# Combining two expert rows per token on TensorE, residual rows loaded earlier, overflow pairs nested

## The chip, the cores and the metric

The kernel runs on one core of a Trainium2 chip (trn2). The metric is the device time of one execution in microseconds. A core has TensorE (PE in the profile), VectorE (DVE), ScalarE (ACT), GpSimd (POOL) and SyncE (SP), which run their own instruction streams and meet at semaphores; 16 DMA engines move data between HBM and SBUF. TensorE writes to PSUM, eight banks of 512 fp32 columns in 128 partitions.

## The reference

One layer of a hybrid decoder for 1024 prompt tokens and 8 sample tokens, width 1024: a mixer (mLSTM and convolution), then a mixture of experts, then a final norm. The change touches the last two.

```python
def hier_moe(x, w_grp, b_grp, w_er, b_er, w_gate, w_up, w_down):
    """x: (N, D). Top-1 expert group, then top-2 experts inside that group."""
    ...
    top_v, top_i = lax.top_k(e_sel, TOP_K)
    top_w = jax.nn.softmax(top_v, -1) * p_g
    ...
        hid = jax.nn.silu(jnp.einsum('nd,edf->nef', x, w_gate[sl])) * jnp.einsum('nd,edf->nef', x, w_up[sl])
        out = out + jnp.einsum('nef,efd->nd', hid * combine[:, sl, None], w_down[sl])
    return out
...
    x = x + g2[:, None] * moe
...
# final: rms_norm(x, final_g)
```

There are 32 experts of width 256; each token uses two of them. Everything is fp32.

## The kernel before

The first 690 us compute the mixer; per tile of 128 tokens they store the residual rows (`x2_scratch`) and the normed rows (`h2_scratch`) to HBM. There are nine tiles: eight of 128 prompt tokens and a ninth of the 8 sample tokens.

The router makes a list of 128 token slots for each of the 32 experts (numbered e = 0 to 31). Slots over 128 go to overflow experts (e = 32 and on), which repeat an expert's weights for further tokens. They come in pairs: up to eight pairs, of which the data decides how many (`np_`, a register) run. Each engine walks through eight `If(np_ > r)` blocks, one after the other, each holding the work of two experts.

For expert e: GpSimd gathers 128 rows into `xg` (`gather`, issued at expert e-3), TensorE transposes them (`x_transpose`, L1405), ScalarE and VectorE split rows and gate and up weights into a high and a low part (`xhi`/`xlo`, `ehi`/`elo`), TensorE makes 24 products with them (`gate_up`, L1418), ScalarE and VectorE make `hid`, TensorE transposes it (`hid_transpose`, L1426), ScalarE copies it to `hT`, and TensorE makes the down products (`down`, L1437, 4 matmuls of 128x512), one expert behind. ScalarE and VectorE copy the result to `ysb`, and GpSimd scatters it to `expert_results` in HBM, one row for each token and choice (`scatter`, L1072).

The order on TensorE within `expert(e)`: transposes of e+1, gate and up products of e, down products of e-1, transposes of `hid` of e. VectorE splits three quarters of the weights of e+1 before it makes `hid` of e, so the last real expert also needs a set of weights behind it, the dummy load at L1013, whose values nobody uses.

SyncE issues all weight loads in one order (`moe_loads`, L990): gate and up of e, then down of e-1. There are four buffers for each (`eraw`, `draw`; `NB = 4`), number `(e + 2) % 4`; overflow experts use numbers 2 and 1 alone. A load waits on the count of gate and up products (`gu_ps`) or of down products (`down_ps`) which frees its buffer, and holds up whatever stands behind it in SyncE's order. For the overflow experts `used(e)` is e-3 for e = 32 and e-1 from e = 33 on.

After the last pair TensorE makes the last down products (L1476). Then VectorE waits for all scatters, signals `experts_done` (L1371), and the tail begins. For each tile, SyncE loads two expert rows a token (`y12`, 1 MB, L1032) and the residual rows (`xf`, 0.5 MB, L1016; the first four tiles' are issued ahead of `experts_done`), ScalarE scales the first row by its weight (L1176), VectorE adds the second times its weight (L1387), multiplies by the gate `g2b` (L1388), adds the residual (L1390), ScalarE makes the norm (L1187 to L1189), VectorE scales (L1379), and SyncE stores `of` (L1043). The tiles go 0 to 8, so the sample tile is last.

In the profile some tiles bear other names: `y` is `y12`, `x_scratch` is `x2_scratch`, `h_scratch` is `h2_scratch`, `out` the output.

Of the kernel before, what the change touches and what calls it, by code (L numbers as in the profile page):

```python
# [22 lines left out]
P = 128  # L23
# [81 lines left out]
def build(nc, x_prompt, x_sample, c_prompt, c_sample, C0, n0, m0, cache, w_ada, b_ada, norm1_g, w_in,  # L105
# [6 lines left out]
    order = list(range(NC_ - 1)) + [NC_, NC_ - 1]  # L112
    x2_dram = nc.dram_tensor("x2_scratch", (NTOK, D), F32, kind="Internal").ap()
# [3 lines left out]
    with ExitStack() as ctx:  # L117
# [11 lines left out]
        def after(name):  # L129

            return STEP[name][1]
# [831 lines left out]
        def wb(e):  # L963

            return (e + 2) % NB if e < NE else 2 - e % 2

        def landed(e):

            return e // NB + 1 if e < NE else NE // NB + (e - NE) // 2 + 1

        def used(e):

            return e - NB + 1 if e < NE + 1 else e - 1

        def gate_up_load(sp, e, expert):

            if e >= NB:
                sp.wait_ge(sem("gu_ps"), used(e))
            for i, w in enumerate((w_gate, w_up)):
                sp.dma_start(eraw[:, wb(e), i, :, :], w[bass.ds(expert, 1), :, :].rearrange("o (p k) f -> p (o k) f", p=P))\  # L980
                  .then_inc(sem(f"gu_in{wb(e)}"), 16)

        def down_load(sp, e, expert):

            if e >= NB:
                sp.wait_ge(sem("down_ps"), used(e))
            sp.dma_start(draw[:, wb(e), :, :], w_down[bass.ds(expert, 1), :, :].rearrange("o (p k) f -> p (o k) f", p=P))\
              .then_inc(sem(f"dn_in{wb(e)}"), 16)

        def moe_loads(sp):  # L990
            sp.wait_ge(sem("h2_ready"), NT)
            sp.wait_ge(sem("c_out"), 64)
            gate_up_load(sp, 0, 0)
            for e in range(1, NE):
                gate_up_load(sp, e, e)
                down_load(sp, e - 1, e - 1)
                if e == NB:
                    sp.dma_start(fgb[:, :], final_g.rearrange("(o n) -> o n", o=1).broadcast_to([P, D]))\
                      .then_inc(sem("fg_in"), 16)
            down_load(sp, NE - 1, NE - 1)  # L1000

            sp.wait_ge(step("nov_ready"), after("nov_ready"))
            np_ = sp.value_load(nov[0:1, 0:1], min_val=0, max_val=NOV // 2)
            for r in range(NOV // 2):
                with sp.If(np_ > r):
                    for j in (2 * r, 2 * r + 1):
                        x = sp.value_load(ovx[0:1, j:j + 1], min_val=0, max_val=NE - 1)
                        gate_up_load(sp, NE + j, x)
                        down_load(sp, NE + j, x)

            sp.wait_ge(sem("gu_ps"), np_ * 2 + (NE - 1))
            for i, w in enumerate((w_gate, w_up)):
                sp.dma_start(eraw[:, wb(NE), i, :, :], w[0, :, :].rearrange("(p k) f -> p k f", p=P)).then_inc(sem(f"gu_in{wb(NE)}"), 16)  # L1013
            def x2_load(t):
                b, m = t % FB, rows[t]
                sp.dma_start(xf[0:m, b, :], x2_dram[t * P:t * P + m, :]).then_inc(sem(f"xf_in{b}"), 16)  # L1016
# [8 lines left out]
            for t in range(NT + FB - 1):  # L1025
                if t < NT:
                    b, m = t % FB, rows[t]
                    if t >= FB:
                        sp.wait_ge(sem("of_ready"), t - FB + 1)
                        x2_load(t)  # L1030

                    sp.dma_start(y12[0:m, b, :, :].rearrange("p c n -> p (c n)"),  # L1032
                                 ye_dram[2 * t * P:2 * (t * P + m), :].rearrange("(t c) n -> t (c n)", c=2))\
                      .then_inc(sem(f"y12_in{b}"), 16)
                if t >= FB - 1:
                    y_out(sp, t - FB + 1)
            for s, v in (("out_done", 16 * 4), ("m_out", 32), ("c_out", 64), ("state_out", 32), ("x2_out1", 16 * 4),
                         ("h2_out", 16 * NT), ("y_out0", 16 * 5), ("y_out1", 16 * 4)):
                sp.wait_ge(sem(s), v)

        def y_out(sp, t):
            sp.wait_ge(sem("of_ready"), t + 1)
            sp.dma_start(y_d[t], of[0:rows[t], t % 2, :]).then_inc(sem(f"y_out{t % 2}"), 16)  # L1043

        def moe_pool(pool, chain):
# [5 lines left out]
            def gather(e, b, free):  # L1051

                if free is not None:
# [7 lines left out]
                                        bounds_check=NTOK - 1, oob_is_err=False).then_inc(sem(f"xg_in{b}"), 16)  # L1061

# [30 lines left out]
            for r in range(NOV // 2):  # L1093
                with pool.If(np_ > r):
                    for e in (NE + 2 * r, NE + 2 * r + 1):
                        expert(e, e % 2, 16 * (e // 2 - 1))
# [3 lines left out]
        def moe_act(act, chain):  # L1100
# [60 lines left out]
            for r in range(NOV // 2):  # L1161
                with act.If(np_ > r):
                    for e in (NE + 2 * r, NE + 2 * r + 1):
                        expert(e, e % 2, 16 * (e // 2 - 1))
# [7 lines left out]
            def weighted(t):  # L1172

                b, m = t % FB, rows[t]
                act.wait_ge(sem(f"y12_in{b}"), 16 * (t // FB + 1))
# [3 lines left out]
            weighted(0)  # L1179
            for t in range(NT):  # L1180
                if t + 1 < NT:
                    weighted(t + 1)
                b, m = t % 2, rows[t]
                act.wait_ge(sem("xsum_ready"), t + 1)
                if t >= 2:
                    act.wait_ge(sem(f"y_out{b}"), 16 * (t // 2))
                chain(act.activation(of[0:m, b, :], xf[0:m, t % FB, :], ACT.Square, accum_out=ssq[0:m, b, 0:1]))  # L1187
                chain(act.activation(ssq[0:m, b, 1:2], ssq[0:m, b, 0:1], ACT.Ln, bias=epst[0:m, :], scale=1.0 / D))
                act.activation(ssq[0:m, b, 1:2], ssq[0:m, b, 1:2], ACT.Exp, scale=-0.5).then_inc(sem("rf_ready"), 1)  # L1189

        def moe_dve(dve, chain):
# [169 lines left out]
            for r in range(NOV // 2):  # L1361
                with dve.If(np_ > r):
                    for e in (NE + 2 * r, NE + 2 * r + 1):
                        expert(e, e % 2, 16 * (e // 2 - 1))
# [10 lines left out]
            def scaled(t):  # L1375

                m, b = rows[t], t % 2
                dve.wait_ge(sem("rf_ready"), t + 1)
                dve.scalar_tensor_tensor(out=of[0:m, b, :], in0=xf[0:m, t % FB, :], scalar=ssq[0:m, b, 1:2], in1=fgb[0:m, :],  # L1379
# [3 lines left out]
            for t in range(NT):  # L1383
                b, m = t % FB, rows[t]
                dve.wait_ge(sem("ya_ready"), t + 1)
                ya, yb = y12[0:m, b, 0, :], y12[0:m, b, 1, :]
                chain(dve.scalar_tensor_tensor(out=ya, in0=yb, scalar=wts[0:m, 1, t:t + 1], in1=ya, op0=ALU.mult, op1=ALU.add))  # L1387
                chain(dve.tensor_tensor(ya, ya, g2b[0:m, t // NC_, :], ALU.mult))  # L1388
                dve.wait_ge(sem(f"xf_in{b}"), 16 * (t // FB + 1))
                dve.tensor_tensor(xf[0:m, b, :], xf[0:m, b, :], ya, ALU.add).then_inc(sem("xsum_ready"), 1)  # L1390
                if t:
                    scaled(t - 1)
            scaled(NT - 1)

        def moe_pe(pe):
# [65 lines left out]
            def expert(e, b, rows_in, free):  # L1461
# [3 lines left out]
                down(e - 1, 1 - b, wb(e - 1), 16 * landed(e - 1), free)  # L1465
# [6 lines left out]
            for r in range(NOV // 2):  # L1472
                with pe.If(np_ > r):
                    for e in (NE + 2 * r, NE + 2 * r + 1):
                        expert(e, e % 2, 16 * ((e + 1) // 2 + 1), e - 2)
            down(np_ * 2 + (NE - 1), 1, wb(NE - 1), np_ * 16 + 16 * landed(NE - 1), np_ * 2 + (NE - 2))  # L1476
# [501 lines left out]
```

## Time and profile before

| | us |
|---|---|
| median of 3 runs | 1176.1 (1175.16 to 1180.02) |
| the profiled execution | 1167.33 |
| its span | 1165.6 |
| mean granted TensorE clock | 0.916 |

| engine | busy us | share of the span |
|---|---|---|
| PE | 971.1 | 83% |
| PEld | 738.7 | 63% |
| DVE | 709.7 | 61% |
| ACT | 442.1 | 38% |
| POOL | 169.6 | 15% |

How to read it: times are us unless marked ns. PE is TensorE's matmuls, PEld its weight loads, SPq the DMA issues of SyncE. One fp32 matmul shows as two records. L1437 is line 1437 of the kernel. A chain is the work that ended last, followed back from the end; "issue" in it is time in which the engine waited for nothing that the profile shows. The granted clock is 1.00 at 2.4 GHz and 0.50 at 1.2 GHz. Busy shares are means over stages with different limits.

### The profile page before, as it was taken

How to read it: one execution, taken by the hardware profiler on the slowest of the kernel's cores; microseconds unless marked ns; L12 is line 12 of the kernel's file. 1: busy time of each engine (PE TensorE's matmuls, PEld its weight loads, DVE VectorE, ACT ScalarE, POOL GpSimd, SP SyncE). 2: the span in 40 equal slices, each digit the busy share in tenths (PEclk: the TensorE clock that was granted, in tenths of full speed). 3: DMA queues.
4: the chain of work that ended last, by engine and by line, in shares of the span. 5: the costliest groups of instructions: out<-in, count | busy, mean ns of one | idle time of the engine just before them, and what ended most of it. 6: DMA issues, size and time to landing. Idle time of an engine off the chain costs nothing.

```text
span 1165.6 us, 12765 instructions
## 1 busy us (share of the span) xinstructions
PE 971.1 (83%) x4881; PEld 738.7 (63%) x4881; DVE 709.7 (61%) x983; ACT 442.1 (38%) x672; POOL 169.6 (15%) x245
## 2 busy tenths in 40 slices
PE   4599999999998779999988355999999999998300
PEld 2398979799997575555554244777677777765100
DVE  3530049988999433555644385677676666664268
ACT  4542132322112442422222132555666666554144
POOL 0000000000000000000000004344444444432000
PEclk9799999999999769999999666999999999999755
DMA  7944411111114500211131582999989999846366
GB/s 283 377 177 170 192 37 37 37 37 37 37 37 143 153 1 19 82 63 55 55 110 57 98 343 65 381 353 354 375 345 365 357 367 378 334 175 251 135 265 255
DMA packets 65490, 215.36 MB, mean 185 GB/s; under 512 B 14304, under 2 KB 35440, under 8 KB 47230
## 3 DMA queue, kind: packets, MB, share of 16 engines
q1 hardware_dynamic: 54622, 197.52, 45.5%
q0 software_dynamic: 10800, 16.93, 4.2%
q8 instruction: 43, 0.70, 0.2%
q14 instruction: 25, 0.20, 0.0%
HBM read 202.81 MB, written 34.49 MB: 204 GB/s over the span
## 4 chain that ended last, share of the span: by engine, by line
PE 74%; DVE 11%; DMA 6%; ACT 5%; issue 4%; SPq 1%; DVEq 0%; POOL 0%; POOLq 0%; ACTq 0%
PE ps L1898 24%; PE ps L1418 16%; PE ps L1437 10%; PE ps L851 10%; PE ps L1405 3%; DMA xt<-in_x_prompt 2%; DMA eraw<-in_w_up 2%; DVE elo L1208 1%; PE ps L1865 1%; PE ps L754 1%; PE ps L777 1%; PE ps L794 1%; PE ps L925 1%; DMA out<-caug 1%; DVE y L1387 1%
## 5 line engine op out<-in xcount | busy, mean ns | idle before, releaser
L1208 DVE TENSOR_TENSOR elo<-eraw,ehi 128x1024 fp32r<-128x1024 f32 x148 | 173.7, 1216 | 21.7 <-ACT ehi L1112 21.7
L1112 ACT ACTIVATE ehi<-eraw 128x1024 fp32r<-128x1024 f32 x148 | 143.9, 1049 | 22.4 <-DMA eraw<-in_w_up 22.4
L1807 DVE SCALAR_TENSOR_TENSOR z<-z,wdT 128x1024 f32<-128x1024 f32 x120 | 144.6, 1276 | 0.0
L1437 PE MATMUL ps<-draw,hT 128*128 128x512 f32 x288 | 131.3, 599 | 12.0 <-issue 12.0
L1898 PE MATMUL ps<-hhi,whi 128*128 128x344 f32 x576 | 124.7, 326 | 6.2 <-ACT hhi L1668 3.2
L1898 PE MATMUL ps<-hlo,whi 128*128 128x344 f32 x576 | 123.7, 324 | 0.1
L1898 PE MATMUL ps<-hhi,wlo 128*128 128x344 f32 x576 | 123.6, 323 | 0.0
L1649 ACT ACTIVATE z<-ps 128x1032 f32<-128x1032 f32 x24 | 24.8, 1034 | 215.6 <-PE ps L1898 206.3
L1898 PEld LDWEIGHTS ps<-hhi,whi 128*128 128x128 f32 x576 | 98.3, 191 | 9.2 <-issue 6.0
L1898 PEld LDWEIGHTS ps<-hhi,wlo 128*128 128x128 f32 x576 | 98.7, 191 | 0.0
L1437 PEld LDWEIGHTS ps<-draw,hT 128*128 128x128 f32 x288 | 55.2, 192 | 67.9 <-issue 65.2
L1898 PEld LDWEIGHTS ps<-hlo,whi 128*128 128x128 f32 x576 | 97.4, 191 | 0.8 <-DVE hlo L1778 0.8
L1736 DVE TENSOR_TENSOR wlo<-wraw,whi 128x1024 fp32r<-128x1024 f32 x24 | 29.3, 1222 | 85.5 <-ACT whi L1643 85.4
L1329 DVE TENSOR_TENSOR xlo<-ps,xhi 128x1024 fp32r<-128x1024 f32 x37 | 45.3, 1224 | 54.6 <-ACT xhi L1116 54.6
L1418 PE MATMUL ps<-ehi,xhi 128*128 128x512 f32 x288 | 76.9, 410 | 0.0
L1047 POOL IOTA ioti<- 128x128 int32 x1 | 0.2, 239 | 497.7 <-DVE marks L1194 497.7
L1418 PE MATMUL ps<-ehi,xlo 128*128 128x512 f32 x288 | 71.2, 389 | 0.0
L1418 PE MATMUL ps<-elo,xhi 128*128 128x512 f32 x288 | 71.1, 389 | 0.0
L1072 POOL DMA_INDIRECT expert_results<-ysb,scur x36 | 60.9, 1693 | 8.0 <-issue 8.0
L1418 PEld LDWEIGHTS ps<-ehi,xlo 128*128 128x128 f32 x288 | 54.1, 188 | 11.3
L1418 PEld LDWEIGHTS ps<-elo,xhi 128*128 128x128 f32 x288 | 54.1, 188 | 11.2
L1342 DVE COPY ysb<-ps 128x512 f32<-128x512 f32 x36 | 24.8, 689 | 58.7 <-PE ps L1437 58.7
(368 smaller groups left out, 1417.3 us busy)
## 6 DMA issues: line engine op xcount, KB each, us to landing
eraw<-in_w_gate SPq DMA_DIRECT2D x37, 1024.0 KB, 6.7
eraw<-in_w_up SPq DMA_DIRECT2D x37, 1024.0 KB, 9.2
draw<-in_w_down SPq DMA_DIRECT2D x36, 1024.0 KB, 9.4
wada<-in_w_ada SPq DMA_DIRECT2D x24, 1024.0 KB, 9.7
wraw<-in_w_in SPq DMA_DIRECT2D x12, 1024.0 KB, 5.3
y<-expert_results SPq DMA_DIRECT2D x8, 1024.0 KB, 7.8
xt<-in_x_prompt SPq DMA_DIRECT2D x8, 512.0 KB, 6.0
wout<-in_w_out SPq DMA_DIRECT2D x1, 4096.0 KB, 15.8
```

Of the source, the lines that this page charges most:

```text
L851: mm = pe.matmul(ps[:, YB + a, :], lhs, wout[:, k, a * 512:(a + 1) * 512], start=(k == 0), stop=(k == KD - 1))
L1072: pool.indirect_dma_start(out=ye_dram, in_=ysb[:, b, :], in_offset=None, out_offset=bass.IndirectOffsetOnAxis(ap=scur[:, b, :], axis=0), b ...
L1112: act.activation(ehi[:, b, :, k, :], eraw[:, wb(e), :, k, :], ACT.Copy).then_inc(sem("ehi_ready"), 1)
L1208: dve.tensor_tensor(elo[:, wb(e), :, k, :], eraw[:, wb(e), :, k, :], ehi[:, b, :, k, :].bitcast(F32), ALU.subtract)\
L1329: dve.tensor_tensor(xlo[:, b, :, :], ps[:, 0:2, :].rearrange("p a (k n) -> p (a k) n", k=4), xhi[:, b, :, :].bitcast(F32), ALU.subtract).t ...
L1342: dve.tensor_copy(ysb[:, b, 512:D], ps[:, 5 + 2 * b, :]).then_inc(sem("y_dve"), 1)
L1405: mm = pe.transpose(ps[:, k // 4, (k % 4) * P:(k % 4 + 1) * P], xg[:, b, k * P:(k + 1) * P], ident[:, :])
L1418: mm = pe.matmul(ps[:, 2, :], x[:, b, k, :], w[:, at, :, k, :], start=(i + k == 0), stop=(i == 2 and k == KD - 1))
L1437: mm = pe.matmul(ps[:, 4 + 2 * b + a, :], hT[:, j, :], draw[:, at, j, a * 512:(a + 1) * 512], start=(j == 0), stop=(j == 1))
L1736: dve.tensor_tensor(wlo[:, u, :, block], wraw[:, u, :, block], whi[:, j % 2, :, :].bitcast(F32), ALU.subtract)\
L1807: dve.scalar_tensor_tensor(out=z[:, GB0 + b, PAD:SC], in0=z[:, U0 + b, w:w + T], scalar=wdT[:, b, w:w + 1], in1=z[:, GB0 + b, PAD:SC], op0 ...
L1898: mm = pe.matmul(ps[0:n, bank + c, 0:TW], w(k), h[:, k, c * TW:(c + 1) * TW], start=first, stop=last)
```

## The change

- Tail: TensorE combines the two expert rows of a token. For every tile and choice GpSimd makes a diagonal matrix of the weights (`dg`, identity times weight, 18 of 128x128), once, during expert 16. In the tail TensorE multiplies `dg` by `y12`, 4 matmuls of 512 columns a tile into two of eight PSUM banks (so four tiles in turn), VectorE multiplies the sum by `g2b` in place in PSUM, adds it to the residual rows, and scales after ScalarE's norm as before. ScalarE's weighting and VectorE's weighted sum are gone.
- The sample tile goes first (`last`). `of` has four buffers for two.
- Residual rows: all nine tiles have places of their own (`xa` for tiles 0 to 3, freed `draw` buffers for the rest), and SyncE issues their loads right after the last weight loads, ahead of `experts_done`.
- Overflow: each pair's `If` stands inside the one before it, on all five engines. The gate and up weights of overflow experts go through all four buffers, the down weights through two as before. SyncE's order for a pair becomes: down of the first, gate and up of the second, down of the second, gate and up of the next pair's first. The last of these serves as the dummy load.

```diff
+    last = [NC_] + list(range(NC_))
...
+        xa = sb(st2, "xa", [P, 4, D])
+        dg = sb(st2, "dg", [P, NT, 2, P])
...
+        def xrow(t):
+            return xa[:, t, :] if t < 4 else draw[:, (0, 3, 2)[t // 2 - 2], t % 2, :]
...
-        xf = sb(st3, "xf", [P, FB, D])
         y12 = sb(st3, "y12", [P, FB, 2, D])
-        of = sb(st3, "of", [P, 2, D])
+        of = sb(st3, "of", [P, FB, D])
...
         def wb(e):
+            return (e + 2) % NB
+
+        def db(e):
             return (e + 2) % NB if e < NE else 2 - e % 2
...
         def gate_up_load(sp, e, expert):
             if e >= NB:
-                sp.wait_ge(sem("gu_ps"), used(e))
+                sp.wait_ge(sem("gu_ps"), e - NB + 1)
...
         def down_load(sp, e, expert):
             if e >= NB:
-                sp.wait_ge(sem("down_ps"), used(e))
...
+                sp.wait_ge(sem("down_ps"), e - NB + 1 if e < NE + 1 else e - 1)
...
+        def overflow(eng, np_, pair):
+            with ExitStack() as inner:
+                for r in range(NOV // 2):
+                    inner.enter_context(eng.If(np_ > r))
+                    pair(r)
...
-            for r in range(NOV // 2):
-                with sp.If(np_ > r):
-                    for j in (2 * r, 2 * r + 1):
-                        x = sp.value_load(ovx[0:1, j:j + 1], min_val=0, max_val=NE - 1)
-                        gate_up_load(sp, NE + j, x)
-                        down_load(sp, NE + j, x)
-
-            sp.wait_ge(sem("gu_ps"), np_ * 2 + (NE - 1))
-            for i, w in enumerate((w_gate, w_up)):
-                sp.dma_start(eraw[:, wb(NE), i, :, :], w[0, :, :]...
...
+            def pair(r):
+                x = further(2 * r)
+                down_load(sp, NE + 2 * r, x)
+                x = further(2 * r + 1)
+                gate_up_load(sp, NE + 2 * r + 1, x)
+                down_load(sp, NE + 2 * r + 1, x)
+                gate_up_load(sp, NE + 2 * r + 2, further(2 * r + 2))
+
+            gate_up_load(sp, NE, further(0))
+            overflow(sp, np_, pair)
...
-            sp.wait_ge(sem("gu_ps"), np_ * 2 + NE)
-            sp.wait_ge(sem("elo_ready"), np_ * (2 * EC) + EC * (NE + 1))
-            for t in range(FB):
-                x2_load(t)
+            sp.wait_ge(sem("down_ps"), NE - 1)
+            for t in range(NT):
+                m = rows[t]
+                if t == NC_:
+                    sp.wait_ge(sem("down_ps"), np_ * 2 + (NE - 1))
+                sp.dma_start(xrow(t)[0:m, :], x2_dram[t * P:t * P + m, :]).then_inc(sem("xf_in"), 16)
...
+            def y12_load(j):
+                t, b = last[j], j % FB
+                m = rows[t]
+                if j >= FB:
+                    sp.wait_ge(sem("yc_ps"), j - FB + 1)
...
+            for j in range(FB):
+                y12_load(j)
+            for j in range(NT + 1):
+                if j + FB < NT:
+                    y12_load(j + FB)
+                if j:
+                    y_out(j - 1)
...
+            def diagonals():
+                pool.wait_ge(step("nov_ready"), after("nov_ready"))
+                for t in range(NT):
+                    for c in range(2):
+                        pool.tensor_scalar(dg[:, t, c, :], ident[:, :], wts[:, c, t:t + 1], None, ALU.mult)\
+                            .then_inc(sem("dg_ready"), 1)
...
                 expert(e, e % 2, 16 * (e // 2 - 1) if e >= 4 else None)
+                if e == NE // 2:
+                    diagonals()
...
-                act.activation(y12[0:m, b, 0, :], y12[0:m, b, 0, :], ACT.Copy, scale=wts[0:m, 0, t:t + 1])\
-                   .then_inc(sem("ya_ready"), 1)
...
-                chain(dve.scalar_tensor_tensor(out=ya, in0=yb, scalar=wts[0:m, 1, t:t + 1], in1=ya, op0=ALU.mult, op1=ALU.add))
-                chain(dve.tensor_tensor(ya, ya, g2b[0:m, t // NC_, :], ALU.mult))
...
+                y = ps[0:m, 2 * b:2 * b + 2, :].rearrange("p b n -> p (b n)")
+                dve.wait_ge(sem("yc_ps"), j + 1)
+                chain(dve.tensor_tensor(y, y, g2b[0:m, t // NC_, :], ALU.mult))
+                dve.tensor_tensor(xrow(t)[0:m, :], xrow(t)[0:m, :], y, ALU.add).then_inc(sem("xsum_ready"), 1)
...
+            pe.wait_ge(sem("dg_ready"), 2 * NT)
+            for j, t in enumerate(last):
+                m, b = rows[t], j % FB
+                pe.wait_ge(sem(f"y12_in{b}"), 16 * (j // FB + 1))
...
+                if j >= FB:
+                    pe.wait_ge(sem("xsum_ready"), j - FB + 1)
+                for a in range(2):
+                    for c in range(2):
+                        mm = pe.matmul(ps[0:m, 2 * b + a, :], dg[0:m, t, c, 0:m], y12[0:m, b, c, a * 512:(a + 1) * 512],
+                                       start=(c == 0), stop=(c == 1))
+                mm.then_inc(sem("yc_ps"), 1)
```

## Rows read from the trace of the kernel before

**Rows 1.** The page, busy time of each engine, share of the span and instructions
```profile
PE 971.1 (83%) x4881; PEld 738.7 (63%) x4881; DVE 709.7 (61%) x983; ACT 442.1 (38%) x672; POOL 169.6 (15%) x245
```

**Rows 2.** Windows: busy us (count) per engine, granted clock, DMA share, GB/s
```profile
1026.00:1036.00 10.00, 10.00 (x44) 7.08 (x43) 6.98 (x7) 6.07 (x9) 4.57 (x6) 1.00 0.41 136
...
1130.00:1140.00 10.00, 0.00 (x0) 0.00 (x0) 9.86 (x9) 4.61 (x10) 0.00 (x0) 0.50 1.00 383
1140.00:1150.00 10.00, 0.00 (x0) 0.00 (x0) 9.85 (x9) 5.42 (x10) 0.00 (x0) 0.50 1.01 415
```

**Rows 3.** Timeline of SyncE's DMA issues: start, us, engine, line, transfer
```profile
1031.97 0.33 SPq L980 DMA_DIRECT2D eraw<-in_w_gate  x1
...
1045.25 0.33 SPq L987 DMA_DIRECT2D draw<-in_w_down  x1
1046.42 0.33 SPq L980 DMA_DIRECT2D eraw<-in_w_gate  x1
...
1072.85 0.33 SPq L987 DMA_DIRECT2D draw<-in_w_down  x1
1074.65 0.35 SPq L1013 DMA_DIRECT2D eraw<-in_w_gate  x1
```

**Rows 4.** The chain that ended last, in order of time: start, us, what
```profile
1046.85 9.16 DMA eraw<-in_w_up
...
1069.39 3.45 PE ps L1437 x8
1075.06 8.53 DMA eraw<-in_w_up
...
1088.76 0.70 PE ps L1426 x2
...
1090.46 11.04 issue
1101.50 5.50 PE ps L1437 x8
...
1112.11 4.73 DMA y<-expert_results
```

**Rows 5.** DMA view, 1000 to 1089, then 1089 to 1102: packets, MB, share
```profile
q8 instruction: 3, 0.05, 0.2%
...
q8 instruction: 4, 0.07, 1.8%
```

**Rows 6.** Timeline of TensorE: start, us, operation, count, idle before it
```profile
1045.87 0.44 PE L1426 MATMUL ps<-ident,hid 128*128 128x128 f32 x2 [0.65 <-DVE hid L1335]
...
1103.34 0.34 PEld L1437 LDWEIGHTS ps<-draw,hT 128*128 128x128 f32 x1 [0.52 <-issue]
```

**Rows 7.** Groups of the tail (busy us, mean ns), and timeline of its end
```profile
L1387 DVE SCALAR_TENSOR_TENSOR y<-y,wts 128x1024 f32<-128x1024 f32 x8 | 10.2, 1281 | 6.1 <-ACT y L1176 6.1
L1379 DVE SCALAR_TENSOR_TENSOR of<-xf,ssq,fgb 128x1024 f32<-128x1024 f32 x8 | 10.2, 1276 | 0.0
...
L1390 DVE TENSOR_TENSOR xf<-xf,y 128x1024 f32<-128x1024 f32 x8 | 9.8, 1225 | 0.3
...
1160.25 1.06 ACT L1187 ACTIVATE of<-xf 8x1024 f32<-8x1024 f32 x1 [3.16 <-DVE xf L1390]
...
1161.99 1.27 DVE L1379 SCALAR_TENSOR_TENSOR of<-xf,ssq,fgb 8x1024 f32<-8x1024 f32 x1 [0.58 <-ACT ssq L1189]
```

**Rows 8.** Groups of the whole span: the output projection's product in PSUM
```profile
L630 DVE TENSOR_TENSOR ps<-ps,bcv 128x1024 f32<-128x1024 f32 x8 | 9.8, 1224 | 5.7 <-PE ps L851 5.7
```

**Rows 9.** The line L1043, the tail's nine stores: issue to landing
```profile
DMA to landing us min/median/max: 2.6/3.4/5.0
```

**Rows 10.** GpSimd: L1071 (ns min/median/max), a 128x128 operation, gathers from 1000 (landing)
```profile
L1071 POOL TENSOR_TENSOR passed<-ones x36: 183/1127/1147, 738.7 to 1107.9; 1x1 f32<-1x1 f32 x36
...
L1589 POOL TENSOR_SCALAR_AFFINE_SELECT ident<-ident 128x128 f32<-128x128 f32 x1 | 0.3, 285 | 0.2 <-POOL ones L1585 0.2
...
xg<-h_scratch,gcur POOLq DMA_INDIRECT x5, 5.3
```

More of the change, by code:

```diff
@@ L1090, in moe_pool @@
                 expert(e, e % 2, 16 * (e // 2 - 1) if e >= 4 else None)
+                if e == NE // 2:
+                    diagonals()
             pool.wait_ge(step("nov_ready"), after("nov_ready"))
             np_ = pool.value_load(nov[0:1, 0:1], min_val=0, max_val=NOV // 2)
[L1093 to L1096, printed above, removed]
+            overflow(pool, np_, lambda r: [expert(e, e % 2, 16 * (e // 2 - 1)) for e in (NE + 2 * r, NE + 2 * r + 1)])
             for b in range(2):
@@ L1160, in moe_act @@
             np_ = act.value_load(nov[0:1, 0:1], min_val=0, max_val=NOV // 2)
[L1161 to L1164, printed above, removed]
+            overflow(act, np_, lambda r: [expert(e, e % 2, 16 * (e // 2 - 1)) for e in (NE + 2 * r, NE + 2 * r + 1)])
             t_copy(np_ * 2 + (NE - 1))
@@ L1170, in moe_act @@
             act.preload_act_table_set(LNEXP)
-            def weighted(t):
-                b, m = t % FB, rows[t]
-                act.wait_ge(sem(f"y12_in{b}"), 16 * (t // FB + 1))
-                act.activation(y12[0:m, b, 0, :], y12[0:m, b, 0, :], ACT.Copy, scale=wts[0:m, 0, t:t + 1])\
-                   .then_inc(sem("ya_ready"), 1)
[L1179 to L1189, printed above, removed]
+            for j, t in enumerate(last):
+                b, m = j % FB, rows[t]
+                act.wait_ge(sem("xsum_ready"), j + 1)
+                if j >= FB:
+                    act.wait_ge(sem(f"y_out{b}"), 16 * (j // FB))
+                chain(act.activation(of[0:m, b, :], xrow(t)[0:m, :], ACT.Square, accum_out=ssq[0:m, j % 2, 0:1]))
+                chain(act.activation(ssq[0:m, j % 2, 1:2], ssq[0:m, j % 2, 0:1], ACT.Ln, bias=epst[0:m, :], scale=1.0 / D))
+                act.activation(ssq[0:m, j % 2, 1:2], ssq[0:m, j % 2, 1:2], ACT.Exp, scale=-0.5).then_inc(sem("rf_ready"), 1)
         def moe_dve(dve, chain):
@@ L1360, in moe_dve @@
             np_ = dve.value_load(nov[0:1, 0:1], min_val=0, max_val=NOV // 2)
[L1361 to L1364, printed above, removed]
+            overflow(dve, np_, lambda r: [expert(e, e % 2, 16 * (e // 2 - 1)) for e in (NE + 2 * r, NE + 2 * r + 1)])
             for b in range(2):
@@ L1464, in expert @@
                 gate_up(e, b)
-                down(e - 1, 1 - b, wb(e - 1), 16 * landed(e - 1), free)
+                down(e - 1, 1 - b, db(e - 1), 16 * down_landed(e - 1), free)
                 hid_transpose(e)
@@ L1471, in moe_pe @@
             np_ = pe.value_load(nov[0:1, 0:1], min_val=0, max_val=NOV // 2)
[L1472 to L1476, printed above, removed]
+            overflow(pe, np_, lambda r: [expert(e, e % 2, 16 * ((e + 1) // 2 + 1), e - 2) for e in (NE + 2 * r, NE + 2 * r + 1)])
+            down(np_ * 2 + (NE - 1), 1, db(NE - 1), np_ * 16 + 16 * down_landed(NE - 1), np_ * 2 + (NE - 2))
+            pe.wait_ge(sem("dg_ready"), 2 * NT)
+            for j, t in enumerate(last):
+                m, b = rows[t], j % FB
+                pe.wait_ge(sem(f"y12_in{b}"), 16 * (j // FB + 1))
+                if j == 0:
+                    pe.wait_ge(sem("y_act"), np_ * 2 + NE)
+                    pe.wait_ge(sem("y_dve"), np_ * 2 + NE)
+                if j >= FB:
+                    pe.wait_ge(sem("xsum_ready"), j - FB + 1)
[4 more added lines that the diff above has]
+                mm.then_inc(sem("yc_ps"), 1)
         block = ctx.enter_context(nc.Block())
```

58 lines of the change are left out of this document (23 added, 35 removed).

## The prediction, made before the changed kernel ran

> **What bounds the kernel now.** I began with the page, whose busy times give TensorE 83% of the span [rows 1]. That average hides stages with different limits, so I cut the end into windows [rows 2]. Up to expert 31 TensorE is full: 10.00 us busy in 10.00, at the granted clock 1.00, one expert per 10.0 us. The change touches only what comes later, so I read three more views of that stretch: the SyncE queue [rows 3], the chain of waits [rows 4], and the DMA view by stretches [rows 5].
>
> Counting backwards from the last gate and up products, experts 32 to 35 are the overflow experts, so np_ is 2 and six of the eight overflow pairs are skipped. Three things are late after expert 32. First, expert 34's weights: issued at 1046.42, landed 9.16 us later, a stall of some 6 us. Second, the weights of the 36th, unused expert, which VectorE splits ahead of the last hidden product: issued from 1074.65, landed 8.53 us after 1075.06 [rows 3, 4]. Third, 11.04 us of "issue" between the last copy-outs and the last down products at 1101.50 [rows 4]. From 1089 to 1102 TensorE's instruction queue fetched 4 blocks, 0.07 MB; in the 89 us before it, 3 [rows 5]. The last transposes start at 1088.76 and the down products at 1101.50: 12.7 us, in which TensorE's program holds nothing but six failing Ifs, each jumping over a body of two experts.
>
> The tail runs from experts_done (1112.0) to 1165.6. VectorE does four full-width operations per token tile (weighted sum, product, sum, scaling; [rows 7]), and TensorE nothing. The DMA engines are full in its middle at 383 and 415 GB/s [rows 2]: each tile moves 1 MB of expert rows, 0.5 MB of residual rows and 0.5 MB out.
>
> **Nesting.** The first failing If (r = 2) now leaves all pairs at once. 12.7 us for 4 fetched blocks is 3.2 us each. I take one block for the one jump: down products 3.2 us after the transposes, a gain of 9.5 us. Bounds: the target is in reach and costs next to nothing (gain 12, taken back to 11.5 by hT, which must still be copied), or a block already on its way comes first, two of them (gain 6.3). I take one block because the six bodies together span the four blocks fetched, and a single jump needs only the block it lands in. The other engines crossed the same six Ifs with nothing of theirs in the chain, so nothing is gained there. Here the Trainium skill speaks against the change: "Advanced Engine Details and Errata", Control Flow Timing, gives a compare-and-branch about 108 ns. By it, six Ifs are an estimated 0.65 us and nesting saves half a microsecond; its "Runtime: NRT & Kernel Launch", Instruction fetch mechanics, has a taken branch to a target outside the fetched part wait for a DMA. The fetched blocks [rows 5] fit the second; the first is rival 1.
>
> **Gate and up weights in four buffers.** Expert 33's load no longer waits for expert 31's products: it was issued at 1031.97 [rows 3] and will follow expert 32's down load, which goes out three experts (30 us) ahead of expert 33's at 1045.25: near 1016.4. It cost TensorE a rest of 0.65 us [rows 6], and that does not reach further, because of what comes next. Expert 34's load has a free buffer some 20 us before it is issued, but in SyncE's order it stands behind expert 33's down load, which still waits for down products 31 and so is issued at 1045.25, as now [rows 3]. So it is issued at 1046.4 again, and the 6 us stall stays. The same holds for expert 35 behind down load 34. The load of the 36th came 1.8 us after down load 35 (1072.85 to 1074.65); six Ifs and a wait lay between. Down load to gate load is 1.17 us elsewhere (1045.25 to 1046.42), so 0.6 to 0.7 us is gained. That carries to the last hidden product, for which these weights are the late arrival: -0.7.
>
> **Residual rows early.** Nine loads, 4.2 MB, at about 1075 to 1080, behind the 36th expert's weights in the same queue, to buffers that are free; the ninth waits for down products 34, one expert after those at 1069.39 [rows 4], so near 1083. They have until about 1110, and at 383 GB/s need 11 us. Before, 2 MB of them moved in the tail. The queue is served largely in order: of four tile loads issued together at 1112.11 the first landed after 4.73 us [rows 4], where an even share of 4 MB at 383 GB/s would be 11. So I take no delay of the weights; bounds 0 and +5 (half of the 4.2 MB going between). They also lie beside the scatter of expert 34, as 2 MB did before.
>
> **Diagonals.** 18 GpSimd operations of 128x128 once, during expert 16. The nearest operation of that size takes 285 ns, but GpSimd's one-element operation beside VectorE's subtraction takes 1127 ns by median against 183 free [rows 10]. So 5 us if free, 20 us if each is held. GpSimd is busy 4.6 us of 10 [rows 2], and a gather is issued two experts, some 20 us, ahead of its transposes and lands 5.3 us later [rows 10], with its issue some 7. So 13 us of delay costs nothing; 15 to 20 would cost up to 7, once. VectorE's wait for rows of an expert cannot be hurt otherwise. I take 10 us of GpSimd time and zero cost: with six holds of 1.1 us and twelve free.
>
> **The tail, from experts_done.** Removed: ScalarE's weighting of one row (beside VectorE's work) and VectorE's weighted sum (L1387, 1.28 us). Added: 4 matmuls a tile, of the form and size of a down product. The eight records of one take 3.45 us at full clock [rows 4]; at 1.2 GHz a record starts every 0.86 us (0.34 after a rest of 0.52, [rows 6]), 6.84 a tile. The last down products began after 12 us of rest at the low clock, rose underway, and took 5.50 [rows 4]. TensorE rests here some 8 us before tile one, so I take 5.5 for it and 3.45 for the rest (bounds 3.45 and 6.84 for the first).
>
> The sample tile comes first: 64 KB, nearest row 2.6 us for 32 KB [rows 9]. TensorE starts at 2.7 and is done at 8.2; the next tile at 11.65 (its load is in by 5.1). VectorE now has three operations a tile: a product in place in PSUM, which exists in the output projection at 1.224 [rows 8], the sum 1.225 and the scaling 1.276 [rows 7]: 3.7. (Before, the product in SBUF took as long as the sum.) Since 3.45 is under 3.7 VectorE sets the pace from there. Tile 9 starts at 11.7 + 7 x 3.7 = 37.6, its sum is ready at 40.0, ScalarE's norm takes 1.75 (1160.25 to 1161.99, [rows 7]) and the scaling 1.3: 43.1. Before it was 1163.26 - 1112.02 = 51.2. Gain 8.1. DMA: 1 MB in and 0.5 MB out, 1.57 MB a tile, is 3.8 to 4.1 us at the rates of [rows 2]. That is above 3.7, with four tiles of lead: 0 to 3 us more, I take 0. The last store is now 512 KB instead of 32: median 3.4 against 2.3 for the small one (1163.3 to the end): +1.2.
>
> **Sum.** -9.5 - 0.7 - 8.1 + 1.2 = -17.1. The span of 1165.6 becomes 1148.5. The profiled execution took 1167.3 in all, 1.7 round its span; the median of the runs is 1176.1, 8.8 above it, and I take that offset as unchanged: 1159.0.
>
> **The rivals.** (1) The 11 us are not the skipped bodies but something that the last down products wait for: then nesting gives nothing. For it speaks that the trace calls it only "issue"; against it, the 4 blocks and that hT, the weights and the freed banks were all there by 1090.5. -7.6: 1168.5. Chance 0.10.
> (2) TensorE stays at 1.2 GHz through the tail, as its bursts there are separated by waits for VectorE and for loads, and becomes the bound: 2.7 + 9 x 6.84 + 5.5 = 69.8 against 51.2, so +18.6, and the whole is +9.6: 1185.7, slower. It decides from 5.8 us a tile on, where the tail eats what the others bring. Against it: TensorE would be busy 3.45 of 3.7, and in the expert stage a rest of 0.65 us [rows 6] cost it nothing; it was after 12 us of rest that it began at the low clock [rows 4, 6]. The Trainium skill, "TensorE: Matmul & The Clock Gate", on psum-queue depth-cycling, tells of such a fall with 512-column matmuls that cycle through banks with short pauses; the trace of before has no such stretch to weigh it. Chance 0.08.
> (3) Transfers bind: the tail runs at 4.1 us a tile (+3) and the residual rows hold back the 36th expert's weights (+5): 1167. Chance 0.12.
>
> **How the numbers follow.** The forecast has 0.60; the last 0.10 is for what I don't see (held diagonals, two blocks together with a cold tile), a fifth of it slower. Range: down to 1152 (an early clock, -2, the jump free, -2, and 3 for the rest), up to 1170 (rivals 1 and 3). Half a per cent, 5.9 us, is about what a measurement can tell: faster means under 1170.2. Faster: 0.60 + 0.08 of rival 1 + 0.09 of rival 3 + 0.05 = 0.82; slower 0.08 + 0.01 = 0.09; same 0.09.
>
> **What would show it.** The transposes of expert 35 to its down products in about 3 us, one or two instruction blocks there instead of four. Expert 34's weights still landing near 1056. The 36th landing at 1083 with the residual loads behind it. In the tail: granted clock 1.00 after tile one, no VectorE line with the weighted sum, a tile in 3.7 us, releaser of VectorE's product not TensorE. GpSimd's 18 products within 15 us and no gap on TensorE near 880 to 900. Wrong if the gap before the last down products stays, if the clock in the tail is 0.50, or if the tail's loads arrive later than TensorE asks.

## The result, and the profile after

| | median us | runs |
|---|---|---|
| before | 1173.59 | 12 (1165.66 to 1180.02) |
| after | 1167.49 | 12 (1158.13 to 1169.93) |
| ratio | 0.9951 | 95% interval 0.993 to 0.9972 |

The change brings 6.1 us, about a third of the 17.1 forecast. The interval lies below 1, so the gain is real; it is about the half per cent that I had called measurable. The profiled executions, 1167.33 before and 1166.67 after, differ by only 0.7 us. The page after (busy time of each engine):

```profile
span 1164.9 us, 12894 instructions
...
PE 1015.6 (87%) x4953; PEld 760.8 (65%) x4953; DVE 698.6 (60%) x974; ACT 432.3 (37%) x663; POOL 186.0 (16%) x263
```

TensorE works 44.5 us more than in [rows 1], VectorE 11 us less. The chain after, in order of time (start, us, what), answers to [rows 4]:

```profile
903.86 9.61 DMA expert_results<-ysb,scur
...
1053.70 10.51 DMA eraw<-in_w_up
...
1083.49 9.84 DMA eraw<-in_w_up
...
1098.50 0.70 PE ps L1444 x2
...
1100.19 4.33 issue
1104.52 5.63 PE ps L1455 x8
...
1111.74 3.25 DMA expert_results<-ysb,scur
1115.28 2.48 DMA y<-expert_results
1117.85 12.68 PE ps L1504 x16
```

Three things stand here. A scatter of 9.6 us has entered the chain in the middle of the experts. The weights of experts 34 and 36 are as late as before. From the last transposes to the last down products it is now 6.02 us (1098.50 to 1104.52), where it was 12.74.

**Where the time went.** The first profile of before was an early one. In the timeline of TensorE (start, us, operation, count) its first down products stand 4.5 us earlier than in a second profile of the same kernel, which took 1175.27 in all (span 1173.5). First that second profile, in a fence of its own, then the first:

```profile
736.10 3.60 PE L1437 MATMUL ps<-draw,hT 128*128 128x512 f32 x8
```

```profile
731.63 3.59 PE L1437 MATMUL ps<-draw,hT 128*128 128x512 f32 x8
```

Nothing that the change touches runs before that point. The second profile is the better partner, near the median of 1173.6. Against it, stretch by stretch between the starts of down products:

| stretch | before, second profile | after | difference |
|---|---|---|---|
| start to down products 0 | 736.1 | 734.4 | -1.7 |
| down 0 to 31 | 310.0 | 314.2 | +4.2 |
| 31 to 32 | 11.2 | 10.0 | -1.2 |
| 32 to 33 (expert 34's weights) | 18.4 | 19.8 | +1.4 |
| 33 to 34 | 10.0 | 10.0 | 0 |
| 34 to 35 (36th weights, failing Ifs) | 23.8 | 16.2 | -7.6 |
| 35 to experts_done | 10.7 | 10.8 | +0.1 |
| experts_done to the end | 53.3 | 49.6 | -3.7 |

The sum is -8.5, of which 1.7 lies ahead of the change: -6.8 for the change, close to the 6.1 of the medians. Rows of one or two us in this table are no more than what two profiles of one kernel differ by: in the first profile of before, 32 to 33 took 16.7 us and 34 to 35 took 22.3, and against it the change is worth only 3.4 us from down products 0 on.

### The profile page after: what moved, and what is told of

Read it like the earlier page. It is cut to its first block, busy times and chain, and to the rows that moved or that the text cites. A ratio compares the mean times of both kernels' runs of the same rounds, so it can differ in the third digit from the quotient of the medians.

```text
span 1164.9 us, 12894 instructions
## 1 busy us (share of the span) xinstructions
PE 1015.6 (87%) x4953; PEld 760.8 (65%) x4953; DVE 698.6 (60%) x974; ACT 432.3 (37%) x663; POOL 186.0 (16%) x263
## 4 chain that ended last, share of the span: by engine, by line
PE 73%; DVE 10%; DMA 7%; ACT 4%; issue 3%; POOL 2%; SPq 1%; POOLq 0%; DVEq 0%; ACTq 0%
PE ps L1928 25%; PE ps L1436 14%; PE ps L857 10%; PE ps L1455 9%; PE ps L1423 3%; DMA eraw<-in_w_up 2%; DMA xt<-in_x_prompt 2%; DVE elo L1228 2%; POOL dg L1094 1%; PE ps L1895 1%; PE ps L931 1%; DMA expert_results<-ysb,scur 1%; PE ps L783 1%; PE ps L1504 1%; PE ps L760 1%
## 5 line engine op out<-in xcount | busy, mean ns | idle before, releaser
L1436 PEld LDWEIGHTS ps<-elo,xhi 128*128 128x128 f32 x288 | 54.1, 188 | 11.2
L1436 PEld LDWEIGHTS ps<-ehi,xhi 128*128 128x128 f32 x288 | 54.4, 199 | 10.4
```

What stands on the lines that cost most here:

```text
L1436: mm = pe.matmul(ps[:, 2, :], x[:, b, k, :], w[:, at, :, k, :], start=(i + k == 0), stop=(i == 2 and k == KD - 1))
```

## The experiments

All times are medians beside runs of the kernel before on the same chip (1173.7, 1172.7 and 1173.0 us in the three groups). "The changed kernel" is the one with the whole change, 1167.5 in its own twelve runs. Where two kernels lie only 2 to 5 us apart their intervals touch or overlap, and the reading goes by the traces.

**The kernel before, once more.**

> The kernel before once more, for a second profile. Theory A: its first profiled execution (1167.3) was early by some 3 us already where the experts start: there the down products of expert 4 came at 731.6, in six profiles of kernels with the same code up to there at 733.9 to 735.2. Then this profile has them near 734.5 and a total near 1173. Rival B: the first profile is typical and the medians differ for another reason; then they stand at 731.6 again.

It took 1175.27, and the down products in question stand at 736.10 (they are those of expert 0; the text on record calls them expert 4's by mistake). This is one more execution, a little later than Theory A had it, and it agrees with A and not with B: the first profile was early, and an offset between profile and median that is taken as fixed mixes this in.

**Diagonals, all at once or two per expert.**

```diff
-                if e == NE // 2:
-                    diagonals()
+                diagonals(e - NE // 2)
```

Each call now makes the two products of one tile.

> The changed kernel, with the 18 diagonals made two per expert (experts 16 to 24) in place of all 18 at once. Theory A: the unbroken 14.85 us on GpSimd held back two gathers and a scatter, so that down products 18 and 19 lie 14.19 us apart instead of 10.00, and 4.2 us went there. Then every pair of down products from 17 to 27 is 10.00 us apart, and the kernel is 4 us faster than the changed one (about 1163.3). Rival B: the products as such slow VectorE or the scatters, wherever they stand; then the 4 us come back as several small rests between experts 16 and 25, and the time stays at 1167.5.

Measured 1162.23 (4 runs; 0.9896, interval 0.983 to 0.9962). In the changed kernel, the diagonals' group (ns min/median/max, first and last start), then GpSimd's timeline, then TensorE's with down products 18 and 19, a fence for each:

```profile
L1094 POOL TENSOR_SCALAR dg<-ident,wts x18: 599/604/2391, 884.6 to 898.8; 128x128 f32<-128x128 f32 x18
```

```profile
884.59 14.85 POOL L1094 TENSOR_SCALAR dg<-ident,wts 128x128 f32<-128x128 f32 x18
...
900.36 1.11 POOL L1085 DMA_INDIRECT xg<-h_scratch,gcur  x1 [0.52 <-issue]
```

```profile
914.37 3.59 PE L1455 MATMUL ps<-draw,hT 128*128 128x512 f32 x8
...
928.56 3.59 PE L1455 MATMUL ps<-draw,hT 128*128 128x512 f32 x8
```

With two per expert, the timelines of GpSimd and of TensorE:

```profile
885.27 1.27 POOL L1095 TENSOR_SCALAR dg<-ident,wts 128x128 f32<-128x128 f32 x2
```

```profile
915.05 3.59 PE L1455 MATMUL ps<-draw,hT 128*128 128x512 f32 x8
925.05 3.59 PE L1455 MATMUL ps<-draw,hT 128*128 128x512 f32 x8
```

14.19 us becomes 10.00, and so are all pairs of down products from 17 to 27. Two diagonals cost 1.27 us of GpSimd and stall nothing: Theory A, B is out. The way it stalls shows in the chain: the gather due at 890 goes out at 900.4, the scatter behind it at 903.9 and, with the gathers made up in a row, lands 9.61 us later, and ScalarE's and VectorE's next copies wait for the buffer that it frees.

**Nesting alone, and everything but nesting.**

```diff
             with ExitStack() as inner:
                 for r in range(NOV // 2):
                     inner.enter_context(eng.If(np_ > r))
                     pair(r)
```

> The kernel before with nothing changed but the nesting of the pairs. Theory A: the failing Ifs cost one fetched instruction block each time TensorE crosses one, and the single jump needs two blocks, as in the changed kernel (6.02 us from the last transposes to the last down products against 12.74). Then this kernel has about 6 us there, two blocks fetched, and is 6.7 us faster than before (about 1167), with the tail and the expert stage unchanged. Rival B: the gap was shortened by something else (weights or banks ready at another time): then it stays near 12.7 us and the time near 1173.6.

> The changed kernel with the pairs' Ifs one after the other again, all else kept. Theory A: the gap before the last down products is back at 12 to 13 us with four fetched blocks, and the kernel is 6.7 us slower than the changed one, about 1174. Rival B: the gap stays at 6 us; the time stays at 1167.5.

Before plus nesting: 1162.63 (0.9907, interval 0.987 to 0.9945). The changed kernel with flat Ifs: 1173.25 (0.999, interval 0.9957 to 1.0022), so the rest of the change is worth nothing without the nesting. Chains, nested alone first:

```profile
1092.29 0.70 PE ps L1425 x2
...
1093.98 2.29 issue
1096.27 6.75 PE ps L1436 x8
```

The same three pieces in the changed kernel with flat Ifs:

```profile
1096.44 0.70 PE ps L1443 x2
...
1098.13 11.37 issue
1109.50 6.52 PE ps L1454 x8
```

Flat 13.06 us, nested 3.98 alone and 6.02 in the changed kernel. The gap belongs to the Ifs. By itself nesting is worth 11 us in the medians (6.5 to 15 by the interval), where 6.7 was expected; in its profile the stretch from down products 34 to 35 takes 13.2 us, against 22.3 and 23.8 in the two profiles of before. That is more than the whole change brings: what stands beside the nesting costs time.

**Residual rows held back.**

```diff
             sp.wait_ge(sem("down_ps"), NE - 1)
+            sp.wait_ge(sem("elo_ready"), np_ * (2 * EC) + EC * (NE + 1))
             for t in range(NT):
```

> The changed kernel with the residual rows' loads held until the 36th expert's weights have been split, as the kernel before did. Theory A: the rows take bandwidth from those weights, which landed 9.5 to 9.9 us after their last issue in the four kernels with early rows against 8.5 to 9.0 in the two without. Then they land in 8.5 to 9.0 and the last hidden product comes 0.9 us sooner, while the rows are still in before the tail, which stays as long: 0.9 faster, 1166.6. Rival B: the difference is chance; nothing moves. Rival C: the rows then land after experts_done or beside the last scatter, and the tail grows by more than 1 us.

Measured 1166.87 (0.9954, interval 0.9938 to 0.9969): no different from 1167.49. Its chain has three differences that cancel:

```profile
1083.43 8.89 DMA eraw<-in_w_up
...
1097.50 0.70 PE ps L1445 x2
...
1101.45 5.59 PE ps L1456 x8
...
1108.62 6.56 DMA expert_results<-ysb,scur
```

The 36th weights land 0.95 us sooner (8.89 against 9.84), the jump takes 3.95 us instead of 6.02, and the last scatter, now beside the rows, takes 6.56 us instead of 3.25. The sum is nothing. The scatter is what Theory C said. Theory A is not shown: these weights landed after 8.53 to 9.39 us in the four profiles with late rows (9.39 in the second of before) and after 9.18 to 9.88 in the six with early rows and the same load order, so the two ranges overlap.

The jump is clearer. In the changed kernel TensorE's queue begins one instruction block between the transposes and the down products, and the next one just behind the start of the down products at 1104.52 (DMA view, packets, MB, share: 1098.5 to 1104.5, then 1104.5 to 1105):

```profile
q8 instruction: 1, 0.02, 1.1%
...
q8 instruction: 1, 0.02, 15.4%
```

Narrower windows give the time at which each block begins. All eleven profiles with nesting have one block in the gap:

| profiles | block begins, us after the transposes | down products, us after that | DMA share in the gap |
|---|---|---|---|
| late rows (2: nesting alone, this run) | 1.0 | 3.0 | 0.42 to 0.46 |
| early rows, SyncE's other order (4, below) | 1.4 to 2.2 | 2.8 to 2.9 | 0.96 to 1.02 |
| early rows, unchanged order (5: the changed kernel, spread diagonals, sample tile last, added products, full-width sample tile) | 3.1 to 3.6 | 3.0 | 0.67 to 0.76 |

With flat Ifs three blocks begin in the gap, at 1.1, 6.9 and 9.9 us in the first profile of before, and a fourth 0.2 us behind the start of the down products. So the last block costs 3 us everywhere, and what differs between the nested kernels is how long it takes until their one block begins. Early rows delay it, also with flat Ifs (first block at 3.8 us instead of 1.1). But the load of the DMA engines alone does not set the delay, since it is shorter where they are fullest. The cause stays open.

**SyncE's order.**

```diff
             def pair(r):
-                x = further(2 * r)
-                down_load(sp, NE + 2 * r, x)
-                x = further(2 * r + 1)
-                gate_up_load(sp, NE + 2 * r + 1, x)
-                down_load(sp, NE + 2 * r + 1, x)
+                gate_up_load(sp, NE + 2 * r + 1, further(2 * r + 1))
+                down_load(sp, NE + 2 * r, further(2 * r))
                 gate_up_load(sp, NE + 2 * r + 2, further(2 * r + 2))
+                down_load(sp, NE + 2 * r + 1, further(2 * r + 1))
```

> The changed kernel with SyncE's order within a pair changed to: gate and up of the second, down of the first, gate and up of the next pair's first, down of the second. Theory A: what made experts 34's and 36's weights late in the changed kernel is that each gate and up load stands behind a down load that waits for down products only two experts old; the buffers were free long before. Then the down products of experts 32 to 34 lie 10.0 us apart (now 10.0, 19.8, 10.0), those of 34 and 35 about 10 (now 16.2, since the jump's 6 us are then hidden behind the down products of 34 only in part), and the kernel is 14 to 16 us faster than the changed one, about 1152.5. Rival B: the DMA engines bind: with the residual rows and 3 MB an expert at 314 GB/s the weights land late again and half of it is given back, about 1160.

Measured 1148.11 (4 runs; 0.978, interval 0.9741 to 0.9819), 19.4 under the changed kernel where 14 to 16 were expected. Its chain:

```profile
1070.04 3.43 PE ps L1453 x8
...
1080.04 3.43 PE ps L1453 x8
...
1084.70 3.26 issue
1087.96 5.38 PE ps L1453 x8
```

The down products of experts 33 and 34 are 10.0 us apart, as are those of 32 and 33, and the last follow 8.1 us after: 28.1 us from 32 to 35 where the changed kernel takes 46.0. No load is in the chain of this stretch any more. Theory A, and the residual rows beside these loads give nothing back. The jump (4.65 us from the transposes at 1083.31) is the only rest left in it.

**The clock at the head of the tail.** Three runs ask why the first two tiles take 12.68 us: another tile order (`last = list(range(NT))`), eight added products, and full-width weights for the sample tile:

```diff
             pe.wait_ge(sem("dg_ready"), 2 * NT)
+            for _ in range(8):
+                pe.matmul(ps[:, 3, :], ident[:, :], fgb[:, 0:512], start=True, stop=True)
```

```diff
+                        if j == 0:
+                            mm = pe.matmul(ps[:, a, :], dg[:, t, c, :], y8[:, c, a * 512:(a + 1) * 512],
+                                           start=(c == 0), stop=(c == 1))
+                            continue
```

(In the second, `y8` has 128 rows: zeros, with the sample rows in the first 8.)

> The changed kernel with the sample tile last, as before the change. Theory A: the four products of 8 by 8 weights at the start do not raise TensorE's clock, so the first two tiles run at 1.2 GHz (6.84 and 5.8 us) and VectorE's steady pace begins 15.3 us after experts_done. With a full tile first the loads take 4.8 us, the first tile about 5.5 and the next 3.45: the pace of 3.6 us begins at 10.3 with nine tiles to go instead of eight, and the last store is the small one (2.3 us against 3.7). Together 2.5 to 3 us faster than the changed kernel, about 1164.7. Rival B: the clock rises no sooner with full tiles, because the rest before them is as long; then the first tile takes 6.84, the second 5, and the tail is no shorter (within 1 us).

> The changed kernel with eight more 128x512 products on TensorE between the last down products and the tail, into a PSUM bank that the tail overwrites; their results are not used. Theory A: the low clock alone makes the first two tiles cost 12.7 us. Then they take 3.45 each, VectorE's steady pace begins 9.5 us after experts_done instead of 15.3, and the kernel is 5.8 us faster than the changed one, about 1161.7. Rival B: the load of the second tile, issued behind the sample rows, lands too late to use it (8.9 us after its issue in the changed kernel's trace at the most); then the pace begins at 12.8 and the gain is 2.5, about 1165.

> The changed kernel, sample tile first, but its eight sample rows stand in a zeroed buffer of 128 rows and are multiplied by full 128 by 128 diagonals (GpSimd zeroes the buffer after its last scatter). Theory A: products of 8 by 8 weights do not raise TensorE's clock and full-width ones do. Then the clock rises during the first tile as it did in the last down products, the first two tiles take about 9.5 us instead of 12.7, and the kernel is 3 us faster than the changed one. Rival B: it is the length of the rest before them, and the first two tiles still take 12.7.

They took 1165.33 (0.9923, interval 0.9894 to 0.9952), 1163.90 (0.9935, interval 0.9907 to 0.9963) and 1164.12 (0.9931, interval 0.9906 to 0.9956). The first two tiles in the chain, in three fences: a full tile first, added products, full-width sample tile (here tile by tile):

```profile
1120.45 9.76 PE ps L1504 x16
```

```profile
1119.46 8.94 PE ps L1506 x16
```

```profile
1111.32 5.76 PE ps L1509 x8
1117.08 3.45 PE ps L1512 x8
```

Full-width products alone (128 rows of the sample tile as well as 128 by 128 weights) bring 12.68 down to 9.21, with nearly the same rest before them (7.93 us against 7.71). So it is not the rest but the 8 by 8 products, through which the clock stayed at 0.50; full-width ones raised it within the first tile. The full tile behind the sample tile of the changed kernel took 5.84 us, as long as the one here that came straight after a rest (5.76). With the added products VectorE's pace began 11.5 us after experts_done, between the 9.5 of Theory A and the 12.8 of B. There the clock held through the sample tile and fell 1 us into the full tile behind it, so part of the gain was lost.

**Together.** All of spread diagonals, order and added products, sample tile first; then the three edits with the sample tile last; then the same with twelve added products:

> The changed kernel with the spread diagonals, the other order of SyncE's loads and the eight added products together. Theory A: the three losses lie in different places and add up: 4.3 + 15 + 5.8, so about 1142.5. Rival B: the added products fall behind the wait for the last down products' own slow start and the gain of the tail is that of the loads only: about 1146; and if the loads of the last experts bind, 1153.

> The changed kernel with three edits: diagonals two per expert, the other order of SyncE's loads, and the sample tile last. Theory A: the gains of the single runs add up: 5.3 of the diagonals, 19.4 of the order, 2.2 of the tile order, so 1140.6. Rival B: as the run with spread diagonals, other order and added products showed (1145.0 where the order alone gave 1148.1), the gains overlap: about 1142.5.

> The same three edits and twelve added 128x512 products on TensorE between the last down products and the tail; their results are not used. Theory A: with a full tile first, TensorE goes from the added products into full-width products after under 2 us of rest, keeps the high clock, and the first two tiles take 6.9 us for 9.8, so it is 2.9 us faster than the same without them. Rival B: the clock falls all the same in the rest before the first tile, or the second tile's rows land later than TensorE could start on them (7 us after experts_done), and the gain is under 1 us.

| | median us | ratio to before | 95% interval |
|---|---|---|---|
| spread, order, 8 products, sample first | 1145.02 | 0.9768 | 0.9729 to 0.9806 |
| spread, order, sample last | 1144.95 | 0.9738 | 0.9707 to 0.9768 |
| the same and 12 products | 1141.81 | 0.9721 | 0.9693 to 0.9749 |

In the first of them the added products bought almost nothing. Weight loads of the sample tile there (timeline, with the rest before each):

```profile
1098.88 0.09 PEld L1504 LDWEIGHTS ps<-y,dg 8*8 8x8 f32 x1 [0.34 <-issue]
...
1100.94 0.13 PEld L1504 LDWEIGHTS ps<-y,dg 8*8 8x8 f32 x1 [0.72 <-issue]
```

The tile starts at the high clock, a record every 0.43 us, and loses it in its middle, at 0.85 from there; the first two tiles take 12.3 us. That 8 by 8 products lose a clock already granted is likely, but not shown apart from the rest of 1.06 us before this tile: the run with twelve products below has a full tile and only 0.16 us of rest. In favour of the products, in the second profile of before TensorE rested 1.00 us before the transposes at 1050.70 and stayed at 1.00. A rest does count when it is long: in the run with the other order the down products at 1087.96, full-width, came after a rest of 4.26 us and lost the high clock after three records. With full tiles first the added products work. The chains without and with them:

```profile
1101.02 9.95 PE ps L1502 x16
```

```profile
1101.84 7.15 PE ps L1504 x16
```

2.8 us, the size that Theory A of that run gave, and the last kernel is the best of all, 1141.8 against 1167.5 for the change and 1173.0 for before. The gains of spread diagonals, order and tile order add up only in part (1144.95 against 1140.6), as Rival B of that run had it. Why is not fully explained; in that profile a scatter issued at 1074.98 and landed 5.71 us later stands in the chain.

## Why the prediction was wrong, step by step

- **Diagonals: "10 us of GpSimd time and zero cost" failed.** They took 14.85 us, 604 ns by median where the nearest row of that size had 285 and I had assumed it for twelve of them. My own bound ("15 to 20 would cost up to 7") held the answer, 4.2 us; I took the value below it. This is the largest miss of a term. Held operations were not the reason that I missed it: even the shortest took 599 ns.
- **Nesting: "one block for the one jump" was right, the 3.2 us from transposes to down products were not.** The one block cost 2.96 us, but the sum had nothing for the time until it begins: 3.06 us here, 1.0 with late rows. The jump took 6.02 us, a gain of 7.4 against the second profile and 6.7 against the first. That lies near my bound for two blocks (6.3), but only one was fetched. The 3.2 us a block came out right by luck: of the four blocks in [rows 5] the last began 0.2 us after the down products, and between the first and the second lay 5.7 us. Rival 1 is out.
- **Gate and up weights: the step was right where it spoke against the change.** Expert 34's weights were issued right behind down load 33 as before, 1053.70 with the whole stage shifted by the 6.9 us that lay ahead, and landed 10.51 us later instead of 9.16. Expert 33's stall went, 1.2 us. The 36th were issued 1.53 us after down load 35 instead of 2.21, the 0.7 us said, but landed 1.3 us slower than in [rows 4] and 0.45 slower than in the second profile, so that next to nothing of it was left (-0.2).
- **Residual rows: they were counted only as bytes taken out of the tail, and cost 2.1 us in the jump,** whose block began that much later with them than with late rows. "No delay of the weights" is neither borne out nor refuted: 9.84 us lie above the 8.53 to 9.39 with late rows, but other kernels with early rows lie within them.
- **The tail's head failed: "5.5 for the first tile and 3.45 for the rest".** Measured 6.84 and 5.8, since I counted the sample tile as a product of a down product's form and size. The pace began 15.3 us after experts_done, not 11.7. Rival 2's low clock ruled two tiles, not nine.
- **The tail's pace, the last store and the supply were right.** VectorE's products in place in PSUM and then the windows after, which answer to [rows 2]:

```profile
1134.16 1.21 DVE L1407 TENSOR_TENSOR ps<-ps,g2b 128x1024 f32<-128x1024 f32 x1
...
1137.74 1.23 DVE L1407 TENSOR_TENSOR ps<-ps,g2b 128x1024 f32<-128x1024 f32 x1
```

```profile
1130.00:1140.00 10.00, 10.00 (x25) 4.49 (x24) 9.34 (x8) 3.30 (x8) 0.00 (x0) 1.00 0.74 257
1140.00:1150.00 10.00, 10.00 (x24) 4.37 (x23) 9.90 (x10) 4.95 (x12) 0.00 (x0) 1.00 0.88 338
```

A tile in 3.6 us (3.7 said), clock 1.00, DMA share below one. The last store took 3.7 us from VectorE's end, +1.3 for +1.2. Rival 3's transfers bound nothing in the pace.
- **The base.** The offset of 8.8 us between profile and median was mostly the early first profile and three high runs; the median of before fell from 1176.1 to 1173.6 with more of them. The range held the measured time, but it spanned 1152 to 1170 and owed its upper part to rivals that did not come true; that the time fell inside is luck, and the size of the gain was far off.

In the sum: forecast -9.5 - 0.7 - 8.1 + 1.2; measured, against the second profile, -7.4 for the jump, +4.2 for the diagonals, about 0 for the weights together (-1.2, +1.4 and -0.2), -5.0 for the tail up to VectorE's end, +1.3 for the store. Of the 10 us that are missing, 4.2 are the diagonals, 3.1 the tail's head, 2.1 the jump and 0.7 the weights. Against the first profile the weights would be +2.8 instead of 0.

The Trainium skill ("Advanced Engine Details and Errata", Control Flow Timing) has a compare-and-branch at about 108 ns. Here six failing ones in a row took 12.7 to 13.4 us on TensorE, so for jumps over large bodies the measurement decides. The Trainium skill also says that a taken branch to a target outside the instructions already fetched waits for a DMA ("Runtime: NRT & Kernel Launch", Instruction fetch mechanics). The traces agree: one block in the gap of every nested kernel, and the down products 3 us behind it. The clock that falls while matmuls cycle through PSUM banks (the Trainium skill, "TensorE: Matmul & The Clock Gate", A second HAM failure mode: psum-queue depth-cycling) was not met: 1.00 in the windows 1130 to 1150 of the cycling tail.

## What to carry to other kernels

Read which load stands behind which wait in a queue before giving a load more buffers: the same buffers with the queue reordered gave 19 us more, where the buffers alone gave one. A burst on an idle-looking engine is priced by the deadline of what is queued behind it, so cut it into pieces. Put failing conditions inside each other where their bodies are large, and begin a TensorE stage after a rest with full-width products.

## What the runs showed of the hardware

- Products of 8 by 8 weights with 512 columns kept TensorE busy for 6.84 us without the granted clock rising above 0.50, although each occupies TensorE as long as a full one (0.85 us at that clock). In another run the clock fell from 1.00 to 0.50 in the middle of them, after a rest of 1.06 us.
- Six failing Ifs, each over a body of two experts, cost TensorE 12.7 to 13.4 us between transposes and down products, with three instruction blocks begun on the way. One jump over all of them took one block and 3.95 to 6.6 us: down products 2.8 to 3.0 us after the block begins, in eleven profiles, and 1.0 to 3.6 us until it begins.
- GpSimd's product of 128x128 with a scalar per partition took 599 ns at least, 604 by median and up to 2391.
